# Two sparse attention layers: compression earlier, one job for all compressed heads, outputs split by other engines

## The edit

The order of the slots becomes: values, inputs of the compression, queries, keys, the four compression slots, u, and the gates of the convolution. The high and the low part of the compression's inputs stand side by side as one stationary block of 60 columns, so one matmul multiplies both by the high weights and a second the high part by the low weights; the two halves are added by a product with a folding matrix. The gates are computed in the same way, transposed. The four jobs of the compressed keys become one: scores of all eight heads in two banks, one softmax over 128x16x15, two transposes for each half, and four value products against a block-diagonal tile vcb. ScalarE now makes both copies of the transposed weights of a job and takes the groups out of o_ps; the splits for the output projection are made by ScalarE and VectorE instead of GpSimd. The taps of the convolution run ahead of their gates, and the output slots stand at steps 10 and 11 of the shorter loop.

```diff
-I_KC, I_U, I_W1, I_C, I_B = 4, 5, 7, 11, 13
+I_KC, I_Q, I_KS, I_W1, I_U, I_C, I_B = 1, 2, 4, 5, 9, 11, 13
...
-        L_STEPS = {0: (4,), 1: (5,), 2: (6,), 3: (7, 8), 4: (9, 10), 5: (11,), 6: (12,), 8: (13,), 9: (14,)}
-        STEP_ROWS, STEP_TURN, STEP_KV = 4, 5, 6
+        L_STEPS = {0: (I_W1,), 1: (I_W1 + 1,), 2: (I_W1 + 2, I_W1 + 3), 3: (I_U,), 4: (I_U + 1,), 5: (I_C,), 6: (I_C + 1,),
+                   7: (I_B,), 8: (I_B + 1,)}
+        STEP_ROWS, STEP_GELU, STEP_KV, STEP_TAPS, STEP_PARTS, STEP_OUT = 2, 3, 4, (6, 7), (8, 9), (10, 11)
...
-                pool.wait_ge(xc_hi_done, l + 1)
-                pool.tensor_tensor(xc_lo, xc, xc_hi.bitcast(F32), ALU.subtract).then_inc(xc_split, 1)
-                for j in range(2):
-                    s = L_IN[l] + I_B + j
-                    split_y(g_free[s % 3], g_nth[s] + 1, wide(j), 4 + 2 * j, 2)
-                for g in range(NH // 2):
-                    split_y(y_made, 8 + 4 * l + g + 1, narrow(g), g, 1)
...
+            jobs.append(dict(mask="cmp", group=NH // 2, first=True, last=False, k_ready=(kc_done, l + 1),
+                             v_ready=(g_free[kv_turn(l)[0]], kv_turn(l)[1] + 1)))
...
+            def gates_part(i, l):
+
+                def part_of(t, ks):
+                    for k in ks:
+                        parts_come(i, t, k)
+                        to = slice(t * P, (t + 1) * P)
+                        pe.matmul(a_ps[0][0:48, to], small[:, k, 1 + l, :, :].rearrange("p a b -> p (a b)"), x_hi[:, k, to],
+                                  start=k == 0 and t == 0, stop=False, skip_group_check=True)
+                        mm = pe.matmul(a_ps[0][0:24, to], small[:, k, 1 + l, 0, :], x_lo[:, k, to],
+                                       start=False, stop=k == KD - 1, skip_group_check=True)
+                    if t == 1 and ks[-1] == KD - 1:
+                        mm.then_inc(narrow_full, 1)
+
+                return part_of
+
+            def fold_rows(l):
+
+                pe.wait_ge(rows_copied, l + 1)
+                for t in range(NT):
+                    mm = mm32(a_ps[1][:, t * 32:t * 32 + 24], rows24[:, t * P:(t + 1) * P],
+                              const[0:48, C_FOLD:C_FOLD + 24])
+                mm.then_inc(rows_folded, 1)
 
...
+                    if jb["mask"] == "cmp":
+                        for t in range(NT):
+                            for p in range(NH // 2):
+                                at, g = (4 * t + p) * NCMP, p // 2
+                                for h in range(2):
+                                    rows = slice(64 * h, 64 * h + 64)
+                                    mm = mm32(a_ps[h][:, at:at + NCMP], sq[rows, p, t * P:(t + 1) * P],
+                                              kc2[rows, g * NCMP:(g + 1) * NCMP])
+                        mm.then_inc(sc_full, 1)
+                        return
...
-                                tr = turned(ps[0:NCMP, t * P:(t + 1) * P], pr[:, t * NCMP:(t + 1) * NCMP])
+                                tr = turned(ps[:, t * P:(t + 1) * P], pc[:, t, h * P:(h + 1) * P])
...
-                    for t in range(len(jb["v"][0])):
+                    if jb["mask"] == "cmp":
+                        bank, count = last_bank(l_of)
+                        pe.wait_ge(g_free[bank], count)
+                        for p in range(NH // 2):
+                            mm = mm32((o_ps, g_ps[bank])[p // 2][:, p % 2 * S:(p % 2 + 1) * S], vcb[:, p // 2, p % 2, :],
+                                      pcT[:, p // 2, :])
+                        mm.then_inc(pv_done, 1)
...
-                begin(2 + 2 * l, token_part(2 + 2 * l, s0), narrow_part(2 + 2 * l, HF + 24 * l, 24))
-                for s in range(s0 + 1, s0 + 4):
+                begin(2 + 2 * l, token_part(2 + 2 * l, s0), gates_part(2 + 2 * l, l))
+                for s in (s0 + I_KC, s0 + I_Q):
+                    rows_slot(s)
+                fold_rows(l)
+                for s in (s0 + I_Q + 1, s0 + I_KS):
                     rows_slot(s)
 
...
-                    w = weights(s, (KD, S))
+                    wh, wl = weights(s, (KD, S))
                     for k in range(KD):
-                        mm = parts_mm(g_ps[first % 3][0:2 * NCMP, kind * S:(kind + 1) * S],
-                                      pick((xc_hi, xc_lo), lambda t: t[:, kind, KD * h + k, :]),
-                                      pick(w, lambda t: t[:, k, :]), kind == 0 and h == 0 and k == 0,
-                                      h == 1 and k == KD - 1)
+                        out_, row = slice(kind * S, (kind + 1) * S), 16 * kind + KD * h + k
+                        pe.matmul(g_ps[first % 3][0:60, out_], xs[:, row, :, :].rearrange("p b c -> p (b c)"), wh[:, k, :],
+                                  start=kind == 0 and h == 0 and k == 0, stop=False, skip_group_check=True)
+                        mm = pe.matmul(g_ps[first % 3][0:30, out_], xs[:, row, 0, :], wl[:, k, :],
+                                       start=False, stop=h == 1 and k == KD - 1, skip_group_check=True)
                     mm.then_inc(used, 1)
...
-                    if i == 12:
-                        pe.wait_ge(mx_done, 2 * (A_L[l] + 12))
-                        pe.wait_ge(y_split, Y_L[l] + 2)
-                        out_slot(L_WO[l], OUT_L, 0)
-                    if i == 14:
+                    if i == STEP_OUT[0]:
+                        pe.wait_ge(mx_done, 2 * (A_L[l] + 9))
+                        out_slot(L_WO[l], OUT_L, 0, (c_lo, 2 * l + 1))
+                    if i == STEP_OUT[1]:
                         for h in range(2):
-                            pe.wait_ge(pt_done[h], A_L[l] + 12)
+                            pe.wait_ge(pt_done[h], A_L[l] + 9)
                         out_slot(L_WO[l], OUT_L, 1)
 
-                for s in range(s0 + 1, s0 + 4):
+                for s in (s0, s0 + I_Q, s0 + I_Q + 1, s0 + I_KS):
                     pe.wait_ge(g_free[s % 3], g_nth[s] + 1)
                 pe.wait_ge(gates_done, l + 1)
-                attention(pairs_sparse(l), A_L[l], lambda g: (o_free, 16 + 4 * l + g + 1) if g < 4 else
-                          (y_made, 8 + 4 * l + g - 3), between)
-                pe.wait_ge(y_split, Y_L[l] + 6)
-                out_pair(L_WO[l], OUT_L, True)
+                attention(pairs_sparse(l), A_L[l], lambda g: (s_out, 4 * l + g + 1), between, l)
+                out_pair(L_WO[l], OUT_L, True, (s_lo, 2 * l + 1))
...
+                    if jobs[i]["mask"] == "cmp":
+                        if h == 0:
+                            act.wait_ge(pc_ready, jobs[i]["k_ready"][1])
+                            act.activation(pc_heads, pc_heads, ACT.Exp, scale=SCALE).then_inc(ex_done, 2)
+                        return
...
+                    halves = (0, 1) if group_copy else (1,)
+                    if jobs[i]["mask"] == "cmp":
+                        for h in halves:
+                            act.activation(pcT[:, h, :], a_ps[2 + h][:, 0:S], ACT.Copy).then_inc(pt_done[h], 1)
+                        return
                     if m >= 1:
                         act.wait_ge(pv_done, m)
-                    p, w = (NCMP, S) if jobs[i]["mask"] == "cmp" else (P, 384)
-                    act.activation(probT[0:p, 1, 0:w], a_ps[3][0:p, 0:w], ACT.Copy).then_inc(pt_done[1], 1)
+                    for h in halves:
+                        act.activation(probT[:, h, :], a_ps[2 + h][:, 0:384], ACT.Copy).then_inc(pt_done[h], 1)
 
                 for i in range(len(jobs) + 4):
+                    if group_copy and i >= 4 and jobs[i - 4]["last"]:
+                        act.wait_ge(pv_done, a0 + i - 3)
+                        group_copy(jobs[i - 4]["group"])
...
+                act.activation(rows24, a_ps[0][0:48, 0:S], ACT.Copy).then_inc(rows_copied, 1)
+                ahead(s0 + I_KC)
+                act.wait_ge(xc_made, 4 * (l + 1))
+                act.activation(xs[:, :, 0, :], xc_all, ACT.Copy).then_inc(xc_hi_done, 1)
+                copy_slot(s0 + I_Q, sq[:, 0:2, :])
+                act.wait_ge(rows_folded, l + 1)
+                act.activation(gates[:, :, :], a_ps[1][:, 0:64].rearrange("p (a b) -> p a b", a=2)[:, :, 0:24],
                                ACT.Sigmoid).then_inc(gates_done, 1)
-                for m in range(2):
-                    copy_slot(s0 + 1 + m, sq[:, 2 * m:2 * m + 2, :])
-                s = s0 + 3
+                copy_slot(s0 + I_Q + 1, sq[:, 2:4, :])
+                s = s0 + I_KS
...
+                    if i in STEP_PARTS:
+                        j = STEP_PARTS.index(i)
+                        s = s0 + I_B + j
+                        act.wait_ge(g_free[s % 3], g_nth[s] + 1)
+                        act.activation(y_hi[:, 4 + 2 * j:6 + 2 * j, :], part[:, j, :].rearrange("p (a b) -> p a b", a=2),
+                                       ACT.Copy).then_inc(c_hi, 1)
+
+                def group_copy(g):
```

(171 more changed lines are left out.)

174 lines of the change are left out of this document (70 added, 104 removed).

## What the kernel has to compute

```python
def compress(k, pos, w1, b1, w2, b2):
    ...
    win = (win + pos).reshape(bsz, g, n_cmp, CMP_BLOCK * dh)
    return jax.nn.gelu(win @ w1 + b1) @ w2 + b2

def hybrid_mixer(h, w_in, cmp_pos, cmp_w1, cmp_b1, cmp_w2, cmp_b2, conv_w, w_o):
    z = h @ w_in
    q, kc, vc, ks, vs, kw, vw, gates, u, bg, cg = jnp.split(z, offsets, axis=-1)
    ...
    o_cmp, p_cmp = cmp_attention(q, kc_c, vc_c)
    idx = select_blocks(p_cmp, s_len)
    o_sel = sel_attention(q, kv(ks), kv(vs), idx)
    o_win = win_attention(q, kv(kw), kv(vw))
    ...
    o_attn = g[0] * o_cmp + g[1] * o_sel + g[2] * o_win
    o_conv = short_conv(u, bg, cg, conv_w)
    return jnp.concatenate([o_attn, o_conv], axis=-1) @ w_o
```

## Baseline

| What | Value |
| --- | --- |
| median of 3 runs | 1512.54 us (1508.71 to 1520.85) |
| the profiled execution, its own time | 1509.37 us |
| its span | 1507.6 us |
| mean granted TensorE clock | 0.964 |
| TensorE busy | 1397.2 us (93%) |
| VectorE busy | 994.2 us (66%) |
| ScalarE busy | 753.0 us (50%) |
| GpSimd busy | 130.9 us (9%) |
| share of the chain that ended last | TensorE 70%, VectorE 11%, ScalarE 7%, issue 6%, DMA 4%, GpSimd 1% |

### One profiled run, no edit

How to read it: one execution, slowest core, us unless ns; L and a number is a source line. 1 busy time by engine, 2 the same in 40 slices (tenths; PEclk the granted TensorE clock), 3 DMA queues, 4 the chain that set the end, 5 groups by cost and what they waited for, 6 DMA issues and landing times.

```text
span 1507.6 us, 22916 instructions
## 1 busy us (share of the span) xinstructions
PE 1397.2 (93%) x9130; PEld 1239.2 (82%) x9130; DVE 994.2 (66%) x1462; ACT 753.0 (50%) x941; POOL 130.9 (9%) x134
## 2 busy tenths in 40 slices
PE   5999998999999989879999999978699999999995
PEld 5999987789988788768999888766688788888884
DVE  5446556565765556765544464774688889898887
ACT  3445467334323235633433335651377677777672
POOL 0000022100002100031222010022100000000000
PEclk9999999999999979989999999998699999999998
DMA  6543333446533533423555544422398988988985
GB/s 224 200 169 114 146 133 112 168 142 222 190 132 126 210 133 127 168 84 140 200 192 176 191 145 167 164 90 118 122 356 318 356 336 310 372 338 320 343 335 227
DMA packets 43676, 305.87 MB, mean 203 GB/s; under 512 B 4864, under 2 KB 5120, under 8 KB 7744
## 3 DMA queue, kind: packets, MB, share of 16 engines
q1 hardware_dynamic: 41328, 295.71, 53.1%
q0 software_dynamic: 2256, 8.88, 1.7%
HBM read 303.52 MB, written 1.05 MB: 202 GB/s over the span
## 4 chain that ended last, share of the span: by engine, by line
PE 70%; DVE 11%; ACT 7%; issue 6%; DMA 4%; POOL 1%; DVEq 0%; POOLq 0%; SPq 0%; ACTq 0%
PE g_ps L541 17%; PE g_ps L543 16%; PE g_ps L542 16%; PE a_ps L541 5%; PE a_ps L543 5%; PE a_ps L542 5%; DMA raw<-w_dram 4%; ACT w_hi L1112 4%; PE a_ps L546 3%; DVE w_lo L1396 3%; PE a_ps L550 2%; PE o_ps L546 2%; ACT prob L1139 1%; DVE tiny L1443 1%; DVE x L1527 1%
## 5 line engine op out<-in xcount | busy, mean ns | idle before, releaser
L1396 DVE TENSOR_TENSOR w_lo<-raw,w_hi 128x2048 fp32r<-128x2048 f32 x240 | 548.7, 2291 | 291.9 <-ACT w_hi L1112 286.8
L1112 ACT ACTIVATE w_hi<-raw 128x2048 fp32r<-128x2048 f32 x240 | 459.0, 1913 | 235.2 <-PE a_ps L543 86.4
L541 PE MATMUL g_ps<-w_hi,x_hi 128*128 128x256 f32 (+1 forms) x720 | 247.8, 344 | 17.1 <-DVE x_lo L1493 12.7
L541 PE MATMUL g_ps<-x_hi,w_hi 128*128 128x256 f32 x880 | 254.5, 289 | 0.0
L542 PE MATMUL g_ps<-x_lo,w_hi 128*128 128x256 f32 x880 | 251.1, 285 | 0.0
L543 PE MATMUL g_ps<-x_hi,w_lo 128*128 128x256 f32 x880 | 250.9, 285 | 0.0
L543 PE MATMUL g_ps<-w_hi,x_lo 128*128 128x256 f32 (+1 forms) x720 | 241.9, 336 | 0.0
L542 PE MATMUL g_ps<-w_lo,x_hi 128*128 128x256 f32 (+1 forms) x720 | 241.5, 335 | 0.0
L541 PEld LDWEIGHTS g_ps<-x_hi,w_hi 128*128 128x128 f32 x880 | 171.3, 195 | 5.1 <-issue 5.1
L542 PEld LDWEIGHTS g_ps<-x_lo,w_hi 128*128 128x128 f32 x880 | 171.3, 195 | 0.0
L543 PEld LDWEIGHTS g_ps<-x_hi,w_lo 128*128 128x128 f32 x880 | 171.1, 194 | 0.0
(11 more groups left out here) (264 smaller groups left out, 2072.8 us busy)
## 6 DMA issues: line engine op xcount, KB each, us to landing
raw<-w_dram SPq DMA_DIRECT2D x279, 1024.0 KB, 4.9
arena<-rows_dram POOLq DMA_DIRECT2D x3, 1024.0 KB, 5.3
x<-x_dram SPq DMA_DIRECT2D x2, 512.0 KB, 7.1
extra<-extra_dram POOLq DMA_DIRECT2D x1, 1024.0 KB, 5.8
extra<-rows_dram POOLq DMA_DIRECT2D x2, 512.0 KB, 3.8
y_spare<-rows_dram POOLq DMA_DIRECT2D x4, 256.0 KB, 4.4
out_dram<-x SPq DMA_DIRECT2D x2, 512.0 KB, 2.6
extra<-gains_dram SPq DMA_DIRECT2D x1, 512.0 KB, 4.6
```

What stands on the lines that cost most here:

```text
L541: pe.matmul(ps, lh, rh, start=start, stop=False, skip_group_check=True)
L1112: act.activation(w_hi[w_place(s)][:, :], raw[PLACE[s]][:, :], ACT.Copy).then_inc(hi_done, 1)
L1396: dve.tensor_tensor(w_lo[w_place(s)][:, :], raw[PLACE[s]][:, :], w_hi[w_place(s)][:, :].bitcast(F32), ALU.subtract).then_inc(lo_done, 1)
```

## Forecast, written ahead of the run

It took TensorE to set the pace where the change acts, with few waits. Per layer 8.3 us of work, 6 of waits and 3 of slow products, less 3 of new waits, made 14.3, so 1484 us (1468 to 1502).

## Measured

Change in run time: -0.3%.

The changed kernel takes 1507.78 us (median of 20 runs, 1505.56 to 1512.14) against 1512.12 us for the kernel before (median of 20, 1508.11 to 1520.85). The ratio is 0.997 with a 95% interval of 0.9959 to 0.998: a gain that is clear of the noise, but of 4.3 us (0.3%) and not of the 28 that were forecast. The first fence is the page of the changed kernel: busy time of each engine, the chain that ended last, and the group of the low parts of the weights, which answers to the earlier trace rows.

What follows compares the result with a forecast made beforehand.

Steps and rivals of the forecast that it cites:

- the 28 that were forecast: Both sparse layers together: 28.6 us saved, at 14.3 us a layer, giving 1484 us.
- Compression, 3.8 us for 32 of 96 products: TensorE, each sparse layer: 32 of 96 compression products go, at 0.12 us from one to the next, 3.8 us.
- Gates, an estimate of 2 us: TensorE, each layer: gates go from 48 products to 32 with narrower stationary blocks, plus a fold, 2 us less.
- 2.5 us of work: TensorE, each layer: compressed heads' transposes and value products done once instead of four times, with fuller operands, 2.5 us less.
- 6 us of waits: TensorE, each layer: 6 of 10.1 us of waits, for VectorE's copies out of o_ps and for kc2, gone.
- 3 us of slow products: Output projection ending each layer: 3 of 4 us gone from products taking 0.43 us instead of 0.23.
- Some 3 us a layer of new waits: First loop steps: 16 short compression products each, less than VectorE's 2.29 us weight split plus softmax; costs some 3 us.
- The forecast's 14.3 us a layer: Each sparse layer's net saving: 8.3 of work, 6 of waits, 3 of slow products, less 3 of new waits.
- The prediction's case against itself: All nine jobs: short first steps and ScalarE's added copies make softmax the pace, 2 us a job, about 1520 us.

## Review

### Why the prediction was wrong

It said 1484 us (1468 to 1502) and the kernel took 1507.78, so the range was missed by 6 us. Term by term, for one layer:

- Compression, 3.8 us for 32 of 96 products: the products went, the time did not. With a third product put back into each block the kernel took 1508.33 us instead of 1507.78.
- Gates, an estimate of 2 us: nothing speaks against it, but it was not measured alone. The stretch ahead of the loop took in one more projection slot, 48 products at 0.12 us or 5.8 us, and grew by 1.0 us in one layer and 3.6 in the other, which leaves 4.8 and 2.2 us for the gates and the other moves in that stretch together.
- One job for the compressed heads, the copies off VectorE, the splits off GpSimd: 2.5 us of work, 6 us of waits, 3 us of slow products, 11.5 in all. The stretch from step 6 on fell by 11.8 us in both layers. That the sums agree is in part luck. Of the slow products at 0.43 us one stretch of ten remains where there were two, about 2 us back instead of 3; TensorE's idle time in the stretch fell by 5.2 us (9.6 to 4.4); and 0.9 us is the twelve products that make the compressed keys and values, which only moved to step 4.
- "Some 3 us a layer of new waits" in the short first steps: this step failed. TensorE's idle time just before and in steps 0 to 5 rose from 5.9 to 16.6 us in the first layer, 9.0 us of it in one wait for vcb, the tile of the compressed values. Some 44 products there stood 0.21 us apart instead of 0.12, where the kernel before had 15, which is 2.7 us more. That is 13.4 us in place of 3. The forecast's 14.3 us a layer becomes 14.3 + 3 - 13.4 = 3.9 us. An old wait of 3.3 us that went is counted both here and in the 6 us of waits taken as gone; without it 0.6 us are left. So much agrees with the 3.5 and 0.4 us that the two layers gained.

The main cause is an order of work on two engines. ScalarE makes the high part of the next weights (1.90 us) behind the exponentials of a step; VectorE makes the low part (2.29 us) behind that and ahead of the next maxima; the next exponentials wait for those. One round of this loop of dependences takes 7.3 to 7.5 us, 9.6 with two slots of weights in it and 10.4 with Gelu. Before the change each of TensorE's steps held 48 products, 5.8 us at 0.12 us each, beside its attention work, 8.1 us together in steps 3 and 4, and mostly hid it. After the change TensorE was through the first three steps, with 16, 16 and 32 products, in 14.2 us instead of 21.0 and then waited for the rounds of the other two engines, which also delay vcb at their end. What shows it: with ScalarE's work between two steps moved ahead of the exponentials, and all work unchanged, the kernel went from 1507.78 to 1482.23 us, while the same move in the kernel before gave only 1512.67 to 1506.60. What in the change exposed the order was not taken apart: TensorE's shorter steps, Gelu that now falls into them, ScalarE's second copy of probT (0.75 us on the chain instead of 0.37), or the earlier step at which vcb's bank is needed.

The prediction compared TensorE's share of a step with VectorE's busy time, weight split plus softmax. That is 4.64 us a step, which VectorE reaches with ScalarE's order changed. It never asked what VectorE waits for in between. The rows were there before the change: in the kernel before, the chain of waits around 590 to 611 us has the same loop, with two of ScalarE's weight copies 7.43 us apart. The view (start us, us, what):

```profile
592.94 1.81 ACT w_hi L1112
594.80 2.17 issue
596.98 0.28 DVE prob L1632
...
600.37 1.81 ACT w_hi L1112
```

The prediction's case against itself named softmax as the pace of all nine jobs, at 1520 us, and laid it to the short first steps and to ScalarE's added copies. It came nearer to what happened than the forecast did. The copies are on the chain (0.75 us for two copies of probT), but with all of them kept and only the order changed, the kernel gained 25.6 us.

The late vcb was a second, smaller part, and the change had made it late: the kernel before makes the compressed tiles ahead of the weight split of the step, the changed one behind it. Put ahead again they brought 10.3 us alone, and 5.2 us on top of ScalarE's new order (1482.23 to 1477.08). Most of what the forecast counted on was there: with ScalarE's new order in both kernels, 1506.60 and 1482.23 us, the change gives 24.4 us of the 28.6.

The Trainium skill, page "Perfetto Trace Analysis", section "Identifying the Most-Contended Engine", advises to find the most contended engine, by its occupancy, and to optimise it first. This case's trace shows the limit of that within a stage: from 595 to 620 us none of the engines was above 70% busy, and the section "Optimization Strategy" of the same page, which has one look for the gaps and the semaphore behind each, is the one that leads to the 2.73 and 2.91 us.

### What to carry to other kernels

Before work is taken from the busiest engine of a software pipeline, follow one step's dependences round the other engines until they come back to the same instruction; that period, and not only the busy time of each of them, is a floor that the shortened steps meet. Where two engines hand each other work twice a step (weights one way, softmax the other), try first the order in which each does the part that depends on nothing of this step before the rest; here that alone gave 25.6 us. Where work moves to another step, keep its place in the order of that step, or ask who waits for it. To test whether a saving is hidden, put the saved work back: if nothing changes, look for the chain.

### What the runs showed of the hardware

The same short wait was followed by different clocks in two kernels. With both orders changed, TensorE waited 2.4 us for vcb, ran some six products (first layer) 0.12 us apart and then about sixteen at 0.21; with the added compression products it waited the same 2.4 us and stayed at 0.12. Both layers show this. Windows from vcb to the end of the step, without the added products:

```profile
612.00:619.00 7.00, 7.00 (x49) 6.87 (x49) 1.50 (x1) 0.67 (x4) 0.00 (x0) 0.76 0.42 150
```

and with them:

```profile
617.00:623.00 6.00, 6.00 (x54) 5.87 (x54) 1.91 (x1) 0.19 (x1) 0.00 (x0) 1.00 0.50 177
```

The kernel with the added products got part of their time back: its step 5 took 10.8 us, against 12.3 without them. Why the granted clock fell in the one and not in the other was not tested.

The load of ScalarE's function table for Gelu took 1.28 us on the chain, and from the end of the last exponential's record to the first Gelu 1.31 us passed (604.01 to 605.32). The Trainium skill, page "ScalarE: Activation LUTs", section "What ACT_TABLE_LOAD costs", gives about 1283 ns for the load and about 2.66 us for a whole switch with its drain. For the load the trace agrees (1283 ns for both loads at that line); for the whole switch it shows the 1.31 us.
